# Hybrid retention and MoBA block: the head read from host layouts, x already transposed, each quarter of x^T with its quarter of the first weights in one transfer

**Profile.** How to read it: one execution, slowest core, us unless ns; L and a number is a source line. 1 busy time by engine, 2 the same in 40 slices (tenths; PEclk the granted TensorE clock), 3 DMA queues, 4 the chain that set the end, 5 groups by cost and what they waited for, 6 DMA issues and landing times.

```text
span 417.2 us, 5490 instructions
## 1 busy us (share of the span) xinstructions
PE 408.1 (98%) x2136; PEld 345.8 (83%) x2136; DVE 268.6 (64%) x282; ACT 207.9 (50%) x263; POOL 45.2 (11%) x32
## 2 busy tenths in 40 slices
PE   7999999999999999999999999999999999999993
PEld 7888888888888888888888888888888888888882
DVE  2875855555768879557588588655566566555515
ACT  5954535433655656494544464444444444444414
POOL 0065120000004314200240000000000000000001
PEclk9999999999999999999999999999999999999997
DMA  8998765666633442846338468765556666650002
GB/s 261 358 348 275 254 200 197 201 203 201 201 102 102 152 150 102 295 160 202 102 101 252 151 191 276 238 195 178 176 183 189 192 196 201 201 201 0 0 1 101
DMA packets 52321, 76.02 MB, mean 182 GB/s; under 512 B 1328, under 2 KB 38480, under 8 KB 52304
## 3 DMA queue, kind: packets, MB, share of 16 engines
q1 hardware_dynamic: 52144, 75.71, 55.9%
q10 hardware_dynamic: 160, 0.07, 0.1%
HBM read 74.73 MB, written 1.05 MB: 182 GB/s over the span
## 4 chain that ended last, share of the span: by engine, by line
PE 96%; DMA 1%; issue 1%; DVE 0%; ACT 0%; POOLq 0%; POOL 0%; DVEq 0%
PE pair L982 30%; PE pair L1014 18%; PE pair L983 15%; PE heads L1217 10%; PE work L1217 5%; PE retv L1217 5%; PE pair L986 5%; PE pair L985 2%; DMA nat_b<-x_dram 1%; PE heads L1083 1%; PE work L1102 1%; PE heads L1091 1%; PE work L1109 0%; PE retv L1130 0%; PE retv L1120 0%
## 5 line engine op out<-in xcount | busy, mean ns | idle before, releaser
L625 DVE TENSOR_TENSOR w_lo<-w_raw,w_hi 128x2048 fp32r<-128x2048 f32 x65 | 153.3, 2362 | 45.0 <-ACT w_hi L387 44.9
L387 ACT CAST w_hi<-w_raw 128x2048 fp32r<-128x2048 f32 x65 | 123.8, 1910 | 24.2 <-PE pair L1014 22.1
L982 PE MATMUL pair<-act_b,w_hi 128*128 128x512 f32 x280 | 100.5, 398 | 0.0
L982 PE MATMUL pair<-act_a,w_hi 128*128 128x512 f32 x224 | 82.1, 406 | 0.0
L983 PE MATMUL pair<-act_b,w_lo 128*128 128x256 f32 x280 | 78.6, 281 | 0.0
L1014 PE MATMUL pair<-w_hi,act_a 128*128 128x512 f32 x224 | 69.9, 390 | 0.0
L983 PE MATMUL pair<-act_a,w_lo 128*128 128x256 f32 x224 | 62.8, 280 | 0.0
L982 PEld LDWEIGHTS pair<-act_b,w_hi 128*128 128x128 f32 x280 | 52.7, 188 | 11.4
L983 PEld LDWEIGHTS pair<-act_b,w_lo 128*128 128x128 f32 x280 | 52.9, 189 | 1.7
L982 PEld LDWEIGHTS pair<-act_a,w_hi 128*128 128x128 f32 x224 | 42.2, 188 | 10.3 <-issue 1.3
L1014 PEld LDWEIGHTS pair<-w_hi,act_a 128*128 128x128 f32 x224 | 42.1, 188 | 8.9 <-issue 0.2
(11 more groups left out here) (149 smaller groups left out, 499.6 us busy)
## 6 DMA issues: line engine op xcount, KB each, us to landing
w_raw<-w_in_dram SPq DMA_DIRECT2D x24, 1024.0 KB, 5.1
w_raw<-w_up_dram SPq DMA_DIRECT2D x16, 1024.0 KB, 5.5
w_raw<-w_down_dram SPq DMA_DIRECT2D x16, 1024.0 KB, 5.0
w_raw<-w_ret_o_dram SPq DMA_DIRECT2D x4, 1024.0 KB, 4.9
w_raw<-w_out_dram SPq DMA_DIRECT2D x4, 1024.0 KB, 5.0
w_raw<-w_in_dram SPq DMA_DIRECT2D x4, 512.0 KB, 8.1
w_raw<-w_moba_o_dram SPq DMA_DIRECT2D x2, 1024.0 KB, 5.2
nat_b<-x_dram SPq DMA_DIRECT2D x2, 512.0 KB, 5.6
```

The source lines that it names most:

```text
L387: nc.scalar.copy(w_hi[:, slot, :], w_raw[:, slot, :]).then_inc(hi_made, 1)
L625: nc.vector.tensor_tensor(w_lo[:, slot, :], w_raw[:, slot, :], w_hi[:, slot, :].bitcast(F32), ALU.subtract).then_inc(lo_made, 1)
L982: nc.tensor.matmul(*whole, start=(k == 0), stop=False)
```

**Timings so far.**

- time, median of 3 runs (range): 418.48 us (418.47 to 418.68)
- the profiled execution: its time, its span: 418.79 us, 417.2 us
- TensorE (PE) busy: 408.1 us, 98%
- VectorE (DVE) busy: 268.6 us, 64%
- ScalarE (ACT) busy: 207.9 us, 50%
- GpSimd (POOL) busy: 45.2 us, 11%
- data moved: 76.02 MB, mean 182 GB/s
- chain that ended last: PE 96%, DMA 1%, issue 1%

**Computes.**

```python
h = rms_norm(x, norm1_g)
z = h @ w_in                                   # 1024 -> 6656
rq, rk, rv, rg, mq, mk, mv, gr, gm = split(z)  # 512 512 1024 1024 512 512 512 1024 1024
ret = group_rms(retention(rq, rk, rv)) * silu(rg)      # 4 heads, chunks of 128
mo  = moba_attention(mq, mk, mv)               # 8 heads of 64; one block of 256, so causal softmax with ALiBi
merged = sigmoid(gr + b0) * (ret @ w_ret_o) + sigmoid(gm + b1) * (mo @ w_moba_o)
x = x + merged @ w_out
x = x + square(relu(rms_norm(x, norm2_g) @ w_up)) @ w_down
out = rms_norm(x, normf_g)
```

**Modification.** The host gives every weight unit as one run of 8 KB per partition (`weights`), and, in `start`, x^T, not yet scaled: per partition `norm1_g` in eight floats, then four pieces of 4 KB, each two tiles of x^T and a quarter of unit 0. The first two pieces are loaded in halves of 64 partitions on two queues (SyncE's and ScalarE's). The transposes of x are gone; x by rows is loaded after unit 3 for the squares alone. The squares, the means, the diagonals and the row factor come later: the row factor stands behind unit 3 on TensorE and was behind unit 1. VectorE writes query, key and gate outputs to their place, and GpSimd scales them there. The products of units 0 to 2 take all high products of a quarter, then the low ones. Ahead of them stand 14 warm-up matmuls in place of 7. Columns of `norm2_g` and `b_gate` are loaded as columns.

```diff
 MLP_CHUNKS = 8
-WARM_UP = 7
-WARM_GAP = 3
+WARM_UP = 14
 FIRST_UNITS = 3
+PIECE = 1024
 
 
...
+    return np.stack([u.reshape(P, UNIT) for u in units], axis=1)
+
+
+def start_pieces(x, norm1_g, first):
+
+
+    import numpy as np
+
+    xt = x[0].T.reshape(KD, P, T).transpose(1, 0, 2).reshape(P, 4, 2 * T)
+    both = np.concatenate([xt, first.reshape(P, 4, QUARTER)], axis=2)
+    return np.concatenate([norm1_g.reshape(KD, P).T, both.reshape(P, 4 * PIECE)], axis=1)
+
...
-        gates = sb("gates", [P, 16, T])
+        staged = sb("staged", [P, 8 + 4 * PIECE])
...
@@ -265,9 +268,23 @@
             return bank[k % 4][:, (k // 4) * T:(k // 4) * T + T]
 
         def x_first(k):
-            if k < 4:
-                return bank[k][:, 0:T]
-            return pair[1][:, k % 2, (k - 4) // 2 * T:(k - 4) // 2 * T + T]
+            a = 8 + k // 2 * PIECE + k % 2 * T
+            return staged[:, a:a + T]
+
+        def first_raw(q):
+            a = 8 + q * PIECE + 2 * T
+            return staged[:, a:a + QUARTER]
+
+        def piece_there(eng, q):
+
+            if q < 3:
+                eng.wait_ge(piece_loaded[q], 32 if q < 2 else 16)
+            else:
+                eng.wait_ge(w_loaded[0], 16)
+
+        def piece(eng, q, a, b, landed):
+            first, last = (8 + q * PIECE if q else 0), 8 + (q + 1) * PIECE
+            eng.dma_start(staged[a:b, first:last], start[a:b, first:last]).then_inc(landed, 16)
...
-            def load(slot, rnd, view, source):
+            def load(slot, rnd):
                 if type(rnd) is not int or rnd > 0:
 
                     sp.wait_ge(lo_made, SLOTS * (rnd - 1) + slot + 1)
-                sp.dma_start(view(w_raw, slot), source).then_inc(w_loaded[slot], 16)
...
-            for u in range(2):
-                for n in range(2):
-                    if u == 0:
-                        part = slice(512 * n, 512 * n + 512)
-                        sp.dma_start(nat_b[:, :, part], x_v[:, :, part]).then_inc(x_loaded[n], 16)
-                    sp.dma_start(wide(w_raw, u)[:, 4 * n:4 * n + 4, :], unit_source(u)[:, 4 * n:4 * n + 4, :]
-                                 ).then_inc(w_loaded[u] if n else first_half[u], 16)
-            for u in range(2, SLOTS):
-                load_before_mlp(u)
-            sp.dma_start(rows[0:8, :], norm2_g.rearrange("a (k p) -> (a k) p", p=P)).then_inc(rows_loaded, 16)
-            sp.dma_start(rows[8:24, :], b_gate.rearrange("a (k p) -> (a k) p", p=P)).then_inc(rows_loaded, 16)
+                source = weights[:, bass.ds(SLOTS * rnd + slot, 1), :]
+                sp.dma_start(w_raw[:, slot:slot + 1, :], source).then_inc(w_loaded[slot], 16)
+
+            piece(sp, 0, 0, P // 2, piece_loaded[0])
+            piece(sp, 1, 0, P // 2, piece_loaded[1])
+            piece(sp, 2, 0, P, piece_loaded[2])
+            piece(sp, 3, 0, P, w_loaded[0])
+            for n in range(2):
+                part = slice(n * UNIT // 2, (n + 1) * UNIT // 2)
+                sp.dma_start(w_raw[:, 1:2, part], weights[:, 1:2, part]).then_inc(w_loaded[1] if n else second_half, 16)
+            load(2, 0)
+            load(3, 0)
+            sp.dma_start(nat_b[:, :, :], x_v).then_inc(x_loaded, 16)
+            sp.dma_start(ident[:, :], consts[:, 0:P]).then_inc(ident_loaded, 16)
+            sp.dma_start(cols[:, :], col_rows).then_inc(cols_loaded, 16)
+            load(*unit(SLOTS))
             sp.dma_start(decay[:, :, :], consts[:, P:P + RET_SCALE_COLS].rearrange("p (h t) -> p h t", h=RET_HEADS)
                          ).then_inc(consts_loaded, 16)
             sp.dma_start(distance[:, :], consts[:, P + RET_SCALE_COLS:]).then_inc(consts_loaded, 16)
-            for u in range(SLOTS, U_OUT):
-                load_before_mlp(u)
+            for u in range(SLOTS + 1, U_OUT):
+                load(*unit(u))
...
-                nc.gpsimd.tensor_tensor(into, branch[:, :, :], factors, ALU.mult).then_inc(scaled_made, 1)
+                nc.gpsimd.tensor_tensor(into, into, factors, ALU.mult).then_inc(scaled_made, 1)
...
-            act.dma_start(ident[:, :], consts[:, 0:P]).then_inc(ident_loaded, 16)
-
-            act.dma_start(g1_rows, norm1_g.rearrange("a (k p) -> (a k) p", p=P)).then_inc(g1_loaded, 16)
-
...
-                for t in range(2):
-                    if n or t:
-                        act.wait_ge(sq_made, 2 * n + t)
-                    nc.scalar.activation(junk[:, 0:512], nat_b[:, t, 512 * n:512 * n + 512], ACT.Square,
-                                         accum_out=sq[:, 2 * n + t:2 * n + t + 1]).then_inc(sq_made, 1)
+            piece(act, 0, P // 2, P, piece_loaded[0])
+            piece(act, 1, P // 2, P, piece_loaded[1])
+
+            def x_squares():
+
+                act.wait_ge(x_loaded, 16)
+                for n in range(2):
+                    for t in range(2):
+                        if n or t:
+                            act.wait_ge(sq_made, 2 * n + t)
+                        nc.scalar.activation(junk[:, 0:512], nat_b[:, t, 512 * n:512 * n + 512], ACT.Square,
+                                             accum_out=sq[:, 2 * n + t:2 * n + t + 1]).then_inc(sq_made, 1)
+
+            def x_hi(k):
+                nc.scalar.activation(act_a[:, k, 0, :], x_first(k), ACT.Copy,
...
             def hi_quarter(u, q):
-                if q == 0 and u < 2:
-                    act.wait_ge(first_half[u], 16)
-                elif q == 2 or q == 0:
-                    act.wait_ge(w_loaded[u], 16)
...
-            x_squares(0)
-            for kind, k in START_ORDER:
-                if kind == "w":
-                    hi_quarter(0, k)
-                    continue
-                if k == 0:
-                    act.wait_ge(cols_made, 1)
-                act.wait_ge(xt_made, k + 1 if k < 4 else KD)
-                if k >= 6:
-                    act.wait_ge(xt_lo, k - 1)
-                nc.scalar.activation(act_a[:, k, 0, :], x_first(k), ACT.Copy,
-                                     scale=cols[:, k:k + 1]).then_inc(xt_hi, 1)
+                if u and (q == 0 or q == 2):
+                    act.wait_ge(second_half if u == 1 and q == 0 else w_loaded[u], 16)
+                source = w_raw[:, u, quarter(u, q)] if u else first_raw(q)
+                nc.scalar.copy(w_hi[:, u, quarter(u, q)], source).then_inc(hi_made if q == 3 else first_hi, 1)
+
+            for q in range(4):
+                piece_there(act, q)
+                if q:
+                    x_hi(2 * q)
+                hi_quarter(0, q)
+                x_hi(2 * q + 1)
             for q in range(4):
                 hi_quarter(1, q)
             make_side(O_QK)
-            x_squares(1)
             for q in range(4):
                 hi_quarter(2, q)
 
@@ -438,6 +440,8 @@
                     make_side(O_QK + u - 1)
                 for v in prepared(u):
                     make_hi(*unit(v))
+                if u == 1:
+                    x_squares()
...
             def branch_out(o, s):
 
-                if s:
-                    dve.wait_ge(scaled_made, s)
-                add_side(o, s, o % 2, branch[:, :, :])
+                into = qk[:, 2 * o:2 * o + 2, :] if o < O_NAT else gates[:, 2 * (o - O_GATE):2 * (o - O_GATE) + 2, :]
+                add_side(o, s, o % 2, into)
 
             def lo_quarter(u, q):
                 dve.wait_ge(hi_made if q == 3 else first_hi, part_count(u, q))
-                nc.vector.tensor_tensor(w_lo[:, u, quarter(u, q)], w_raw[:, u, quarter(u, q)],
+                source = w_raw[:, u, quarter(u, q)] if u else first_raw(q)
+                nc.vector.tensor_tensor(w_lo[:, u, quarter(u, q)], source,
                                         w_hi[:, u, quarter(u, q)].bitcast(F32), ALU.subtract
                                         ).then_inc(lo_made if q == 3 else first_lo, 1)
 
-            dve.wait_ge(cols_t, 1)
-            nc.vector.tensor_copy(cols[:, 0:8], pair[0][:, 1, 0:8]).then_inc(cols_made, 1)
-            dve.wait_ge(cols_made, 1)
-            for kind, k in START_ORDER:
-                if kind == "w":
-                    lo_quarter(0, k)
-                    continue
-                dve.wait_ge(xt_hi, k + 1)
+            def x_lo(k):
+                if k:
+                    dve.wait_ge(xt_hi, k)
                 nc.vector.scalar_tensor_tensor(out=act_a[:, k, 1, :], in0=x_first(k),
-                                               scalar=cols[:, k:k + 1], in1=act_a[:, k, 0, :].bitcast(F32),
+                                               scalar=staged[:, k:k + 1], in1=act_a[:, k, 0, :].bitcast(F32),
                                                op0=ALU.mult, op1=ALU.subtract).then_inc(xt_lo, 1)
+
+            piece_there(dve, 0)
+            nc.vector.tensor_scalar(act_a[:, 0, 0, :], x_first(0), staged[:, 0:1], None, ALU.mult).then_inc(x0_hi, 1)
+            dve.wait_ge(x0_hi, 1)
+            for q in range(4):
+                x_lo(2 * q)
+                lo_quarter(0, q)
+                x_lo(2 * q + 1)
```

(212 more changed lines are left out.)

**Effect.** Run time stayed within half a per cent, up by 0.33%.

The changed kernel takes 419.59 us (median of 7 executions, 419.46 to 421.21) against 418.68 us for the kernel before (7 executions, 418.47 to 419.21). The ratio is 1.0033, interval 1.0019 to 1.0048: slower by a third of a per cent. The seven times fall into two groups, a lower one of 419.46, 419.48, 419.52 and 419.59, with a mean granted clock of 0.996 to 0.997, and an upper one of 420.89, 421.05 and 421.21, with 0.992 to 0.993.

What follows compares the result with a forecast made beforehand. TensorE, busy 98% of the span, was taken to bound the kernel. 3.8 us gained, less 2.3 and some tenths of waits, plus a tenth or two, left about 1.5 us: 416.9 us, range 414.8 to 418.6.

Steps and rivals of the forecast that it cites:

- the end of unit 0: TensorE, head: unit 0 was to end near 12.2 us, 3.8 us earlier than before.
- the landing of unit 5: Loads: 9.2 MB at 400 GB/s were to land near 26.5 to 27 us, so the row starts near 31.5.
- the wait: TensorE behind unit 3, before the factor row: about 2.3 us, from near 29.1 to near 31.5.
- the gain of 3.8 us in unit 0: TensorE, head: no transposes, first 0.53 MB near 5.0 us, about 1.45 us of VectorE per piece; 3.8 us earlier.
- The way to the slower side: Loads stay at 350 GB/s: unit 5 near 30, row near 34.6 against 33.3, kernel 419.8 us; chance of slower 0.12.
- The small wait that was put ahead of unit 3: TensorE at unit 3: some tenths, as four squares of about 0.75 stand before the copy that frees an output.
- missing transposes of the rows: A gain of a tenth or two for transposes and a wait no longer made later.

**Why the prediction was wrong.**

The prediction was 416.9 us, faster by 1.5; the changed kernel takes 419.59, slower by 0.9. Its mechanism was right in outline: TensorE gains in unit 0 (the first 1 MB of weights) and gives it back at the row factor, called the row here, the product that spreads the factors of the first norm. It needs two diagonals from VectorE, which stand there behind unit 5's rest (the low part of its weights). Two of its times came some 2 us later than forecast: the end of unit 0 and the landing of unit 5.

- **Main cause of the loss: the order on VectorE.** The changed kernel makes the diagonals behind the rest of unit 5, though their inputs were ready at 30.66 us. TensorE ended unit 3 and waited 2.49 us for them. With the diagonals alone moved ahead of that rest, and nothing else changed, the row started 2.32 us earlier and the kernel took 417.09 us, faster than before (ratio 0.9963). The prediction named this path and gave the wait 2.3 us.
- **The step that failed: the gain of 3.8 us in unit 0.** It measured 1.83 us (copy of its output at 14.35 for 16.18). The prediction had the first piece near 5.0 us; it could be used at 5.79. It let one piece follow the other every 1.45 us; the second came 2.3 us after the first (8.11). These two make 1.7 of the 2.0 us that are missing. A piece of 0.53 MB every 1.45 us needs 365 GB/s, the rate at which the kernel before ran from 5.0 us on; the changed kernel moved some 230 GB/s up to 7.5 us. The 236 and 285 GB/s of the kernel before between 2.5 and 5 us were a warning, but no row of it showed that the low level would last 2.5 us longer. What sets that level isn't explained.
- **Part of it is the cut into halves of 64 partitions.** With pieces 0 and 1 whole on one queue, the first was used at 4.83 us and unit 0's copy started at 13.39. With the diagonals moved as well, the kernel took 416.46 us, 0.63 less than with them alone. The Trainium skill, DMA: Bandwidth & Descriptors, Rules for kernel authors, advises one 128-partition transfer in place of two to disjoint halves. The trace agrees: 4.83 us whole, 5.79 in halves on two queues, 5.53 in halves on one. Whole pieces too ran at only some 240 GB/s up to 6.75 us.
- **The landing of unit 5 failed with it, and it is what set the time.** It was put at 26.5 to 27 us; ScalarE could start on it at 28.94, and that time plus copy, rest and diagonals is the row's start at 33.62, where 31.5 was forecast. As long as TensorE waits there, unit 0's own end doesn't reach the end of the kernel: with products of ones filling the wait, unit 0 ended 0.22 us later and the row started 0.04 us later; with whole pieces unit 5 and the row both came 0.89 us earlier and the time, group against group, fell by 0.8. So even with the 3.8 us in unit 0, this landing would have given about the same time; that last step is worked out from the rows, and no run moved unit 0 alone. The wait came out at 2.49 for 2.3 us by luck, as both of its ends were some 2 us late.
- **Why unit 5 landed late is known in part.** By the transfer rates its 9.2 MB had been moved by about 26.9 us, at the late end of the forecast, since some 410 GB/s from 7.5 us on made up for part of the slow start. But a load is there only with the last of its sixteen parts. In the trace those of unit 5 landed from 27.19 us on, fifteen by 27.55 and the last at 28.92. Unit 3's had all landed between 17.54 and 17.93. The kernel before has such a straggler too, a smaller one (fifteen parts of unit 5 by 26.79, the last at 27.63). A packet of 16 KB of instructions, 1.03 us long from 20.71 us, stands between; that it puts one part back isn't shown.
- **A price that was missing, beside the median: the clock.** In three of seven executions the time was 420.9 to 421.2 us and not 419.5. A profile of such an execution, with whole pieces, shows the granted clock going from 1.00 to 0.50 (2.4 to 1.2 GHz) in a wait of 2.56 us and back 3 us after its end. With products of ones that fill the wait, all of 11 executions were from 419.47 to 419.70 us. So the idle stretch costs its own length in every execution and some 1.5 us more in a part of them. The fall doesn't come each time: the profiled execution of the changed kernel went through 2.49 us of idleness at 1.00. The Trainium skill, TensorE: Matmul & The Clock Gate, Part 1, says of the rise under sustained matmuls that its point varies from run to run; here it was the fall that came in some executions of the same kernel and not in others. The median of 419.59 us is of an execution without it, so the clock isn't why the forecast missed.
- **The way to the slower side was named, and underrated.** The prediction gave 419.8 us for loads that stay at 350 GB/s, with a chance of 0.12, for which unit 5 lands near 30 us and the row starts near 34.6. The time came near that figure by luck: unit 5 landed at 28.92 and the row started at 33.62, 1.0 us earlier than in that case, and by its sum that would have been 418.8. The sum had left out the row's own 0.35 us on TensorE (33.62 to the next product at 33.97).
- **The rest held.** The small wait that was put ahead of unit 3 didn't come, which was worth some tenths. In-place scaling on GpSimd, 8 KB loads and the missing transposes of the rows together move the time by a tenth or two: the shift was 0.82 us at 56 us and 0.73 near the end, against 2.49 less 1.83.

**What to carry to other kernels.**

When a small step that the critical engine waits for (here two diagonals of 0.48 us) is moved, write down what stands ahead of it on its own engine and when that can start; a big step that waits for a transfer, placed ahead of it, hands its whole lateness on, and what the critical engine gained before the wait is then lost. Size the first microseconds of a kernel by the transfer rate of those microseconds, not by the steady one, and leave room in the range where the order and shape of the first loads are new. Put a load's landing at its last part, not where its bytes divided by the mean rate would end. Where TensorE must wait as here for 2.5 us in mid-kernel and the wait can't go, products that nobody reads keep the clock and make the time even, but moving the wait's cause is worth more (2.4 us against at most 1.5).

**What the runs showed of the hardware that wasn't expected.**

- A wait of 2.49 to 2.56 us cost about 1.5 us more in some executions (3 of 7; 6 of 8 with whole pieces) and not in others. The one of them that was profiled shows the granted clock going from 2.4 to 1.2 GHz; for the others it is inferred from the time and a mean clock of 0.991 to 0.993. The profiles of two kernels with waits of 2.49 and 2.54 us show no fall. The kernels with a wait of at most 0.25 us there, or with the wait filled, showed no such time in 24 executions.
- The transfers of all kernels with the new layout ran at about 230 to 250 GB/s for their first 1.14 to 1.24 MB and then rose to about 400 within a few slices of 0.25 us, at 6.75 to 7.75 us, whichever way the pieces were cut, queued, or the later issues held back. The DMA engines counted as busy for nearly all of both stretches.
- Two transfers to halves of the partitions made the same 0.53 MB usable 0.7 us (one queue) to 0.96 us (two queues) later than one transfer to all.
- For units 4 to 8 the last of a load's sixteen parts landed 1.4 us behind the other fifteen in the changed kernel, and 0.85 to 0.9 us behind in the kernel before; for units 1 to 3 it was 0.1 us behind or less.
